# Gate rows of the first layer's join: stored and spread by broadcast loads instead of f32 TensorE products, with a new order

## The chip, the cores and the metric

One Trainium2 chip, the same program on all 8 of its cores. The metric is the device time of the slowest core in microseconds. The eight cores work on different tokens with shared weights and don't exchange data.

## What is computed

A two-layer backbone over 12 blocks of 128 tokens (six segments of 256 tokens) and a width of 1024 per core. The reference, cut to what matters here:

```python
for l in range(DEPTH):
    sh_c, sc_c, g_c = jnp.split(cond_ctx @ ada_w[l] + ada_b[l], 3, axis=-1)
    sh_l, sc_l, g_l = jnp.split(cond_lat @ ada_w[l] + ada_b[l], 3, axis=-1)
    h_c = rms_norm(x_c, norm_w[l]) * (1.0 + sc_c) + sh_c
    h_l = rms_norm(x_l, norm_w[l]) * (1.0 + sc_l) + sh_l
    ...   # layer 0: even_mixer (gated scans, 8 heads), layer 1: odd_mixer (retention, 8 heads)
    x_c = x_c + g_c * out_c
    x_l = x_l + g_l * out_l
y_prompt = rms_norm(x_c, final_norm_w)
y_sample = rms_norm(x_l, final_norm_w)
```

The gate `g` is a row of 1024 numbers per condition. In the residual it multiplies every token row, so the row must stand on all 128 partitions. A core needs two such rows in each layer: that of segment 0 (blocks 0 to 7) and that of segment 4 (blocks 8 to 11).

## The kernel before

**Stages.** Loads and the modulation of layer 0 (to about 60 us), layer 0's six head periods (to about 317 us), the join of the layers (to about 382 us), layer 1's eight heads (to about 610 us), the last output projection and norm.

**Layer 0 and the join run by an order written out by hand**: `ORDER` holds for each engine a list of short names, and each engine's program walks through its list in order; the waits on semaphores are worked out from the names. A name is a letter and indices: `h` and `H` transposes of the normed input into hT for layer 0 and 1 (token quarter q, chunk); `q k a b g v l y z` input projections of a head (8 products of 512 columns each, v 16 of 256, y and z one of 512), `m` columns or rows of the modulation (m04 and m05 are the two halves of layer 0's gate rows, m0 to m3 of index 1 those of layer 1), `n` the gate row spread over partitions; `L X M` logarithm, exponentials and scaled keys of head p, quarter q, direction d (`E C A B` are GpSimd's share); `T` keys turned, `S` scores and their mask, `K` key-value products and the chain of states, `O` outputs and their gating, `R` their group norm; `J` a half block of layer 0's output projection (line 758) and on VectorE its multiply by the gate row (line 1558), `Y` the residual of a block (line 1567) and its norm statistics, `N` the normed block. On GpSimd `W V Q Z w` are loads of weights: Q0 and Q1 the two halves of w_o, Z05 the piece of ada_w for m05, w0 and w1 layer 1's first head weights (w_h).

**Banks.** The eight PSUM banks are handed out in turn by TensorE's list: an item's bank is its place in the list modulo 8, and it waits until the item eight places ahead has been read out.

**Gate rows.** TensorE computes m04 and m05 as rows [6, 512] in PSUM, VectorE adds the bias rows and writes `grow` [6, 1024] (line 1462). Four units `n` (c = 0, 1 for the segments 0 and 4, hf = 0, 1 for the halves) then spread a row over 128 partitions: one f32 product of a one-hot column against `grow` (line 744), and one ScalarE copy into `gbc0[c]` (line 1063). VectorE's first J multiply waits for these copies. Layer 1 does the same with memory: `gates1` on SyncE stores `grow` to six rows of the output y that are written over later (line 2045), waits, and loads two of them with a partition broadcast into `gbc1` (line 2050).

**SyncE's queue at the join**, in order: two state stores of head pair 5, four x blocks for the residual (line 2020, they wait for the last M on VectorE), a table (line 2087), four states of layer 1 (line 2039), cosT and sinT (lines 2091 and 2092, after m05), two state stores, then in turn the store of a finished block x1 (line 2025) and the load of the next x block into the freed one of four buffers.

Of the kernel before, what the change touches and what calls it, by code (L numbers as in the profile page):

```python
# [93 lines left out]
def gate0(n, q, d):  # L94
# [13 lines left out]
        O120 S2100 R110 K200 K210 T201 v20 K211 R100 g320 b30 v25 S2010 T220 a32 K201 b32 T221 S2210 q30 m13 K220 R120 y40 K221 S2200 O210 O200 q31 g410 q32
        g300 S3000 g310 T300 z41 v24 O220 v23 k40 T311 S3110 R210 z40 S3010 R200 K311 T301 k41 q40 S3100 T310 y42 g420 K300 v22 S3200 g400 K310 T321 K301 y41
        q42 z42 T320 R220 K321 k42 O310 q41 S3210 K320 O300 v34 T400 v35 y50 S4001 O320 v30 z50 k50 v31 S4111 T411 S4000 y52 g421 S4110 K400 S4010 v32 T421  # L110
        S4011 k52 K411 T420 K421 z52 v33 T401 z51 R300 S4210 q50 S4211 K420 R320 y51 S4201 T410 q52 K401 g401 R310 S4200 K410 q51 S4101 S4100 O421 g411 g521
        O420 O411 g511 T520 S5200 O410 S5201 O401 k51 m04 R420 R411 K520 S5210 T521 O400 g500 S5211 g510 g520 K521 T511 g501 S5001 S5110 S5111 O521 O520 R421
        m05 R521 S5010 T501 S5100 R410 K511 S5000 R520 n11 T500 n10 R401 T510 K500 S5101 K501 S5011 n01 K510 J81 R400 J80 J91 O500 J90 R500 O501 Ja1 O511 O510
        Ja0 R501 Jb1 Jb0 n00 J01 J00 J10 R511 J11 R510 J20 J21 H23 J31 H25 J30 J41 J40 J50 J51 H20 J60 H01 H24 H26 H07 H00 J61 J70 J71 H22 H03 H06 H27 H21 H04
        H02 H05 H17 H16 H13 H15 H12 H10 H11 H14
# [93 lines left out]
def build_program(debug=False):  # L209
# [40 lines left out]
    with ExitStack() as st:  # L250
# [2012 lines left out]
```

## Time and profile before

| | us |
|---|---|
| median of 3 runs | 673.26 (673.13 to 675.22) |
| profiled execution | 674.5 |
| its span, slowest core (core 1) | 673.0 |
| spans of the eight cores | 667.6 to 673.0 |
| TensorE busy | 600.0 (89%) |
| ScalarE busy | 478.7 (71%) |
| VectorE busy | 446.7 (66%) |
| GpSimd busy | 244.2 (36%) |

All times in the rows are those of core 1 from its span's start, unless said otherwise. Line numbers are those of the kernel before. PE is TensorE, DVE VectorE, ACT ScalarE, POOL GpSimd, SP SyncE. The tiles P, S, X, Y, O are PSUM banks; `mem` is one large tile in SBUF that holds most buffers, so a row is told by its line rather than by its tile.

### The profile page before, as it was taken

To read this page: it belongs to the slowest core of one execution; us is meant where nothing else is said; L and a number is where in the kernel's file an instruction comes from. 1 tells how busy PE (TensorE), PEld (TensorE's weight loads), DVE (VectorE), ACT (ScalarE), POOL (GpSimd) and SP (SyncE) were. 2 spreads that over 40 slices of the span, in tenths; PEclk is the share of its full clock that TensorE was granted. 3 is DMA by queue.
4 is the path that set the end of the run, shared out by engine and by line. 5 is a ranking of instruction groups with operands and counts; after the bars stand their busy time and mean duration, and the time that the engine had idled before them with its cause. 6 is when DMAs were issued, how large, how long until landed. Compare 5 with 4: busy or idle time off the path is not lost.

```text
span 673.0 us, 14183 instructions; the slowest of 8 cores (667.6 to 673.0 us)
## 1 busy us (share of the span) xinstructions
PE 600.0 (89%) x4528; PEld 358.1 (53%) x4528; DVE 446.7 (66%) x777; ACT 478.7 (71%) x842; POOL 244.2 (36%) x302
## 2 busy tenths in 40 slices
PE   0019999999999899999999699999999999997994
PEld 0017565666655576554544457464755646454442
DVE  0304658879998898886589924564756557476776
ACT  1607999998889889885475725766767566575685
POOL 6000134466765534546320003233141323304374
PEclk9999999999999999996999899999999999998898
DMA  7999335055643620539978564231534217227344
GB/s 204 208 170 229 62 63 111 18 119 103 120 92 69 107 57 2 121 79 192 277 252 227 114 108 79 56 81 34 122 60 107 48 57 142 59 76 230 130 168 177
DMA packets 41796, 79.56 MB, mean 118 GB/s; under 512 B 3534, under 2 KB 28778, under 8 KB 38908
## 3 DMA queue, kind: packets, MB, share of 16 engines
q0 software_dynamic: 7408, 40.16, 32.5%
q1 hardware_dynamic: 34316, 38.50, 18.1%
q8 instruction: 38, 0.62, 0.4%
q14 instruction: 34, 0.28, 0.1%
HBM read 90.47 MB, written 22.04 MB: 167 GB/s over the span
## 4 chain that ended last, share of the span: by engine, by line
PE 69%; ACT 10%; DMA 8%; DVE 6%; issue 5%; POOL 1%; DVEq 0%; ACTq 0%; another core or an unknown queue 0%; POOLq 0%; SPq 0%
PE P L622 19%; DMA mem<-ada_w 7%; PE P L804 6%; PE P L758 4%; PE S L622 3%; PE O L622 3%; PE Y L758 2%; PE O L898 2%; PE X L622 2%; PE X L758 2%; PE S L876 2%; PE Y L864 1%; DMA mem<-x 1%; PE O L901 1%; PE X L638 1%
## 5 line engine op out<-in xcount | busy, mean ns | idle before, releaser
L622 PE MATMUL P<-hT,mem 128*128 128x512 bf16 x736 | 170.8, 379 | 3.5 <-ACT mem L1214 2.0
L622 PEld LDWEIGHTS P<-hT,mem 128*128 128x128 bf16 x736 | 70.3, 98 | 81.9 <-issue 7.1
L1915 POOL TENSOR_TENSOR mem<-mem 128x512 bf16<-128x512 f32 x24 | 27.8, 1156 | 140.8 <-ACT mem L1253 134.4
L1812 POOL TENSOR_TENSOR xe<-mem,zero 128x8 f32<-128x8 f32 x36 | 11.2, 321 | 116.0 <-DVE mem L1473 115.9
L1473 DVE TENSOR_TENSOR_SCAN mem<-consts_sb,mem 128x516 f32<-128x516 f32 x36 | 49.9, 1387 | 4.1 <-DVE mem L1471 0.5
L1635 DVE TENSOR_TENSOR mem<-P,mem 128x512 bf16<-128x512 f32 x32 | 21.8, 683 | 38.0 <-PE P L622 38.0
L804 PE MATMUL P<-mem,hT 128*128 128x256 bf16 x384 | 45.3, 273 | 0.2 <-DVE mem L1638 0.2
L622 PE MATMUL S<-hT,mem 128*128 128x512 bf16 x176 | 40.8, 379 | 0.0
L1657 DVE TENSOR_TENSOR mem<-S,mem 128x512 bf16<-128x512 f32 x48 | 32.7, 684 | 11.6 <-PE S L876 11.4
L804 PEld LDWEIGHTS P<-mem,hT 128*128 128x128 bf16 x384 | 37.5, 98 | 5.3 <-issue 0.7
L1885 POOL TENSOR_TENSOR ogT<-ogT,mem 128x512 bf16<-128x512 bf16 x24 | 29.6, 1235 | 27.9 <-ACT mem L1164 23.0
L1649 DVE TENSOR_TENSOR mem<-X,mem 128x512 bf16<-128x512 f32 x32 | 22.1, 691 | 23.1 <-PE X L827 22.9
L576 PE MATMUL O<-scondT,mem 128*128 128x6 bf16 x160 | 5.0, 172 | 33.5 <-DMA mem<-ada_w 33.5
L758 PE MATMUL P<-mem,ogT 128*128 128x512 bf16 x144 | 34.8, 391 | 0.0
L1868 POOL TENSOR_TENSOR mem<-mem 128x512 bf16<-128x512 f32 x24 | 26.5, 1108 | 22.6 <-DVE mem L1528 22.5
L1906 POOL TENSOR_TENSOR mem<-mem 128x1024 bf16<-128x1024 bf16 x16 | 34.0, 2147 | 0.1
L622 PE MATMUL O<-hT,mem 128*128 128x512 bf16 x144 | 33.7, 379 | 0.2 <-ACT mem L1079 0.2
L1690 DVE SCALAR_TENSOR_TENSOR ogT<-O,colsA,mem 128x512 bf16<-128x512 f32 x24 | 18.0, 750 | 21.4 <-POOL mem L1915 21.4
L1229 ACT ACTIVATE mem<-Y,wtok 128x512 bf16<-128x512 f32 x32 | 20.2, 683 | 16.7 <-PE Y L844 16.7
L1494 DVE SCALAR_TENSOR_TENSOR mem<-mem 128x512 bf16<-128x512 f32 x36 | 26.6, 738 | 6.7 <-ACT mem L1127 2.9
L1243 ACT ACTIVATE mem<-O 128x512 bf16<-128x512 f32 x24 | 14.2, 591 | 22.9 <-PE S L912 16.2
L1206 ACT CAST mem<-P 128x512 bf16<-128x512 f32 x24 | 14.1, 586 | 20.4 <-PE P L804 20.4
(398 smaller groups left out, 1525.4 us busy)
## 6 DMA issues: line engine op xcount, KB each, us to landing
mem<-ada_w POOLq DMA_DIRECT2D x12, 1024.0 KB, 12.7
y<-mem SPq DMA_DIRECT2D x14, 512.0 KB, 4.2
mem<-x POOLq DMA_DIRECT2D x3, 2048.0 KB, 20.3
mem<-w_h POOLq DMA_DIRECT2D x6, 1024.0 KB, 11.0
mem<-x SPq DMA_DIRECT2D x12, 512.0 KB, 5.9
mem<-w_h POOLq DMA_DIRECT2D x8, 768.0 KB, 8.6
mem<-w_v POOLq DMA_DIRECT2D x8, 512.0 KB, 8.5
mem<-w_o POOLq DMA_DIRECT2D x4, 1024.0 KB, 12.7
```

The lines of the kernel that those rows point to most:

```text
L622: mm = eng.matmul(bank[:, :], lhsT=W[:, kc, c0:c0 + 128], rhs=hT[:, kc, tok0:tok0 + 512], start=kc == 0, stop=kc == 7)
L758: mm = eng.matmul(bank[:, :], lhsT=ogT[:, ch, b * 128:(b + 1) * 128], rhs=Wo[hf][:, ch, :], start=ch == 0, stop=ch == 7)
L804: mm = eng.matmul(bank[:, j * 256:(j + 1) * 256], lhsT=hT[:, kc, (b0 + j) * 128:(b0 + j + 1) * 128], rhs=Wv1[g % 2][:, kc, :], start=kc == ...
L1473: eng.tensor_tensor_scan(out=lx[d][q], data0=starts, data1=lx[d][q], initial=0.0, op0=ALU.mult, op1=ALU.add if (d == 0) == (p < 4) else AL ...
L1494: eng.scalar_tensor_tensor(out=qt[d][q], in0=Ep[ix % 2], scalar=BIG, in1=qr[q], op0=ALU.min, op1=ALU.mult)
L1635: eng.tensor_tensor(out=xbf1[i % 2], in0=bank[:, :], in1=sinb[:, c:c + 512], op=ALU.mult).then_inc(*d_t2.up(key))
L1649: eng.tensor_tensor(out=dst, in0=RB[:, :], in1=t1_t, op=ALU.add).then_inc(*d_q.up(key))
L1657: eng.tensor_tensor(out=P1[n % 4].rearrange("p a t -> p (a t)"), in0=S[n % 2][:, :], in1=Dm[h % 2].rearrange("p a t -> p (a t)"), op=ALU.m ...
L1868: eng.tensor_tensor(out=Sn1[d][:, b0:b0 + 4, :], in0=U1[d][:, b0 + d:b0 + d + 4, :], in1=ge1[:, 8 * d + b0:8 * d + b0 + 4].unsqueeze(2).to ...
L1885: eng.tensor_tensor(out=og, in0=og, in1=rr[Ra.index(e) % 2], op=ALU.mult).then_inc(*g_r.up(e))
L1906: eng.tensor_tensor(out=qd[d].rearrange("p (s t) -> p s t", t=256), in0=q1[h % 2][:, 0:1024].rearrange("p (s t) -> p s t", t=256), in1=Er[ ...
L1915: eng.tensor_tensor(out=rs1, in0=r1[n % 2], in1=gates(h)[:, p * 512:(p + 1) * 512], op=ALU.mult).then_inc(*g_w.up((h, p)))
```

## The change

The four `n` units leave TensorE's and ScalarE's lists. A new function `gates0` on SyncE stores `grow` after m04 and m05 have been added, waits for the store and for the last q, k, g unit of head pair 4 (whose weights lie where gbc0 goes), and loads the two rows with a partition broadcast, that of segment 4 first. It is called after the four x blocks, the table and the states of layer 1, and ahead of cosT, sinT and the last state stores. VectorE's J multiply waits for these loads, the reload of the bias row waits for the store in place of the `n` units. The lists of all four engines are new from their first item on. The diff, cut to its core:

```diff
-        kinds = "qabvgklyzmn"
+        kinds = "qabvgklyzm"
...
-        st_gr = line("st_gate_rows", ["g"], 16)
+        st_gr = line("st_gate_rows", [0, "g"], 16)
+        ld_gb0 = [line("ld_gate0_%d" % c, ["g"], 16) for c in range(2)]
...
-                elif u[0] == "n":
-                    pe.wait_ge(*d_u0.at(("m", 0, 5)))
-                    mm = gate_row(u[1], u[2], bank)
...
-            def gate_row(c, hf, bank):
-                return eng.matmul(bank[:, :], lhsT=consts[0:NSEG, C_ID + 4 * c:C_ID + 4 * c + 1].to_broadcast([NSEG, 128]),
-                                  rhs=grow[:, hf * 512:(hf + 1) * 512], start=True, stop=True)
...
-                if u[0] == "n":
-                    act.wait_ge(*p_u0.at(last0([x for x in units0(4) if x[0] in "qkg"])))
-                    eng.copy(out=gbc0[n][:, u[2] * 512:(u[2] + 1) * 512], in_=bank[:, :]).then_inc(*a_u0.up(u))
...
-                dve.wait_ge(*a_u0.at(("n", 0 if b < 8 else 1, hf)))
+                dve.wait_ge(*ld_gb0[0 if b < 8 else 1].end())
...
+            def gates0():
+
+                for hf in range(2):
+                    sp.wait_ge(*d_u0.at(("m", 0, 4 + hf)))
+                eng.dma_start(out=y_d[512:512 + NSEG, :], in_=grow).then_inc(*st_gr.up(0))
+                sp.wait_ge(*st_gr.at(0))
+                sp.wait_ge(*p_u0.at(last0([x for x in units0(4) if x[0] in "qkg"])))
+                for c in (1, 0):
+                    eng.dma_start(out=gbc0[c], in_=y_d[512 + 4 * c, :].partition_broadcast(128)).then_inc(*ld_gb0[c].up("g"))
+
             def gates1():
...
+                for c in range(2):
+                    sp.wait_ge(*ld_gb0[c].end())
                 sp.wait_ge(*d_gr.at((1, 5)))
...
                     for h in range(2):
                         state1_in(h)
+                    gates0()
                     sp.wait_ge(*p_u0.at(("m", 0, 5)))
                     eng.dma_start(out=cosb, in_=cos_d[:, 0:1024]).then_inc(*ld_cs.up("c"))
...
-            sp.wait_ge(*p_u0.at(last0([("n", c, hf) for c in range(2) for hf in range(2)])))
+            sp.wait_ge(*st_gr.at(0))
```

The lists around the seam, TensorE and VectorE before and after:

```
PE before:  m04 R420 R411 K520 S5210 T521 O400 g500 S5211 g510 g520 K521 T511 g501 S5001 S5110 S5111 O521 O520 R421
            m05 R521 S5010 T501 S5100 R410 K511 S5000 R520 n11 T500 n10 R401 T510 K500 S5101 K501 S5011 n01 K510 J81 R400 J80 J91
            O500 J90 R500 O501 Ja1 O511 O510 Ja0 R501 Jb1 Jb0 n00 J01 J00 J10 ...
PE after:   m04 T520 T521 S5211 O400 S5200 K520 O401 T511 K521 R420 S5111 S5210 g500 g520 R421 K511 O520 S5110 g510 g501 T500
            T501 S5100 O521 S5010 R520 m05 T510 K500 R521 K501 R401 S5011 S5000 S5001 S5101 K510 J80 J90 R400 O501 J81 J91 R501 Ja1 Ja0
            O500 R500 Jb0 R410 Jb1 O510 J00 J01 J11 J10 ...
DVE before: M511 m04 K520 M501 S5210 O400 M500 K521 S5211 S5110 S5001 S5111 M510 O521 O520 m05 S5100 S5010 S5000 K511 K501
            S5011 K500 S5101 J80 J81 K510 Y8 J91 N8 J90 Y9 O501 Ja1 ...
DVE after:  M511 m04 S5211 S5200 O400 K520 M501 K521 O401 S5210 S5111 M500 M510 S5110 K511 O520 S5100 O521 S5010 m05 K500 K501
            K510 S5001 S5011 S5000 O501 S5101 J80 J81 Y8 J90 J91 Y9 Ja1 Ja0 N8 O500 Ya ...
ACT before: X500 g500 T511 g510 g520 g501 X510 O521 O520 A50 ...
ACT after:  ... T520 R411 O400 T521 X501 A50 T511 R420 O401 X500 X510 R421 g500 g520 O520 g510 T500 g501 ...
POOL before: ... E501 R310 A52 Z05 E511 E510 E500 R411 K520 K521 R420 A50 Q1 R421 B50 R521 R520 K511 w0 R410 R401 w1 ...
POOL after:  ... E511 E501 Q0 E510 R411 A50 Z05 K520 K521 B50 Q1 R420 R421 K511 R520 R521 K500 w1 K501 K510 R400 w0 ...
```

## Rows read from the trace of the kernel before

**Rows 1.** The page's part 4: the chain that ended last, shares by engine.
```profile
PE 69%; ACT 10%; DMA 8%; DVE 6%; issue 5%; POOL 1%; DVEq 0%; ACTq 0%; another core or an unknown queue 0%; POOLq 0%; SPq 0%
```
**Rows 2.** Busy time by stretch; columns in the first line.
```profile
core 1: us, PE busy (x) PEld busy (x) DVE busy (x) ACT busy (x) POOL busy (x), PEclk, DMA share, GB/s
100.00:300.00 200.00, 195.47 (x1763) 122.34 (x1760) 173.97 (x305) 181.44 (x300) 109.63 (x178) 1.00 0.42 83
300.00:324.00 24.00, 24.00 (x163) 11.38 (x161) 12.31 (x26) 14.23 (x25) 14.45 (x19) 0.72 0.85 176
324.00:350.00 26.00, 26.00 (x163) 13.02 (x162) 21.38 (x30) 15.61 (x33) 6.64 (x6) 1.00 0.88 274
350.00:375.00 25.00, 21.70 (x136) 11.56 (x135) 23.93 (x31) 13.84 (x31) 1.96 (x2) 0.97 0.67 190
```
**Rows 3.** The chain in order of time, 296 to 400: start, us, what.
```profile
307.76 1.05 PE S L744 x2
...
309.27 2.00 PE X L744 x2
...
317.27 3.52 PE Y L758 x8
...
323.65 1.73 PE O L758 x8
...
352.54 9.19 DMA mem<-x
```
**Rows 4.** Busy time in slices of 2.5 us, columns as in Rows 2.
```profile
310.00:312.50 2.50, 2.50 (x15) 0.83 (x13) 0.00 (x0) 2.12 (x4) 2.48 (x4) 0.50 0.90 193
...
322.50:325.00 2.50, 2.50 (x13) 1.08 (x11) 1.10 (x2) 0.76 (x2) 1.16 (x1) 1.00 1.00 206
```
**Rows 5.** Timeline of DVE: start, us, line, op, tiles, count, idle before.
```profile
303.41 0.68 DVE L1495 SCALAR_TENSOR_TENSOR mem<-mem 128x512 bf16<-128x512 f32 x1
...
305.33 0.67 DVE L1462 TENSOR_TENSOR mem<-O,mem 6x512 f32<-6x512 f32 x1
306.42 0.69 DVE L1536 TENSOR_TENSOR mem<-Y,consts_sb 128x512 bf16<-128x512 f32 x1 [0.42 <-PE Y L688]
...
323.90 0.69 DVE L1558 TENSOR_TENSOR mem<-P,mem 128x512 f32<-128x512 f32 x1 [5.17 <-PE P L758]
...
325.11 1.69 DVE L1528 SCALAR_TENSOR_TENSOR mem<-mem,X 128x128 f32<-128x128 f32 x4
...
382.52 0.69 DVE L1635 TENSOR_TENSOR mem<-P,mem 128x512 bf16<-128x512 f32 x1 [0.38 <-PE P L622]
```
**Rows 6.** Timelines of PE (m04) and ACT (the exponentials of X510).
```profile
286.65 1.90 PE L581 MATMUL Y<-mem,scondT 128*6 128x512 bf16 x8
...
301.47 0.63 ACT L1126 ACTIVATE mem<-mem 128x512 f32<-128x512 f32 x1
```
**Rows 7.** Timeline of SyncE's DMA issues at the join and in layer 1.
```profile
304.16 1.96 SPq L2020 DMA_DIRECT2D mem<-x  x4
...
306.75 2.36 SPq L2039 DMA_DIRECT2D mem<-s0r  x4
...
583.85 0.30 SPq L2045 DMA_DIRECT2D y<-mem  x1
585.78 0.84 SPq L2050 DMA_DIRECT2D mem<-y  x2
```
**Rows 8.** DMA issues in short stretches: KB, median to landing; last core 0's L2020.
```profile
mem<-x SPq DMA_DIRECT2D x1, 512.0 KB, 20.2
...
mem<-s0r SPq DMA_DIRECT2D x2, 64.0 KB, 23.6
...
mem<-cosT SPq DMA_DIRECT2D x1, 512.0 KB, 23.1
...
mem<-ada_w POOLq DMA_DIRECT2D x1, 1024.0 KB, 8.7
...
mem<-y SPq DMA_DIRECT2D x2, 512.0 KB, 4.5
...
DMA to landing us min/median/max: 4.5/6.5/11.3
```

More of the change, by code:

```diff
@@ L108 @@
[L108 to L115, printed above, removed]
+        h20 h22 h25 h21 h26 h24 h04 h23 h00 h03 h01 h27 h05 h07 h06 h02 b02 a02 v05 v04 a00 g020 b00 v00 q00 h13 h12 h11 h17 h15 v01 b10 h16 h14 h10 l40 q02
@@ L116 @@
+        T501 S5100 O521 S5010 R520 m05 T510 K500 R521 K501 R401 S5011 S5000 S5001 S5101 K510 J80 J90 R400 O501 J81 J91 R501 Ja1 Ja0 O500 O511 R500 Jb0 R410
+        Jb1 O510 J00 J01 J11 J10 R511 J20 H25 J21 H26 R510 H22 J31 H27 J30 H21 J41 J40 J51 J50 H24 J60 J61 J71 J70 H05 H00 H20 H07 H03 H02 H06 H23 H01 H04 H16
+        H15 H14 H11 H13 H12 H10 H17
     """,
     "ACT": """
-        h26 h22 h00 h20 h02 h04 h24 h06 a02 v05 L020 v00 s5 s6 s7 s4 e1 a00 b00 v04 q00 g020 b02 h12 h14 h10 h16 L001 L000 L021 g100 b01 q01 X001 L011 X000
@@ L128 @@
+        A42 v30 X410 q52 T421 v33 X520 T420 v35 k52 R320 T401 R300 g411 g401 T410 R310 k51 X521 y51 L511 O421 O411 O420 g511 g521 L510 q51 X511 A52 O410 v32
+        T520 R411 O400 T521 X501 A50 T511 R420 O401 X500 X510 R421 g500 g520 O520 g510 T500 g501 T501 O521 R520 R521 T510 R401 R400 O501 R501 Y8 O500 Y9 O511
+        R500 Ya O510 Yb R410 Y0 R511 Y1 H22 R510 Y2 H26 Y3 Y4 Y5 Y6 H00 H24 H20 Y7 H04 H02 H06 H14 H16 H12 H10
     """,
     "DVE": """
-        h25 h27 h21 h23 h03 h01 h07 h05 X020 c4 c6 c7 c5 h15 h11 h13 h17 X001 X000 X021 M001 M000 X011 X010 M011 M021 X101 m10 S0010 X100 X111 M020 M010 S0000
@@ L135 @@
-        X520 S4210 S4211 K420 S4201 X521 K401 X500 S4200 K410 S4101 O421 S4100 X501 M520 O411 O420 X511 S5200 X510 M521 S5201 O410 O401 M511 m04 K520 M501
-        S5210 O400 M500 K521 S5211 S5110 S5001 S5111 M510 O521 O520 m05 S5100 S5010 S5000 K511 K501 S5011 K500 S5101 J80 J81 K510 Y8 J91 N8 J90 Y9 O501 Ja1
-        O500 Ja0 Ya O511 O510 N9 Jb1 Jb0 Yb J01 Na J00 Y0 J10 Nb J11 Y1 N0 J20 J21 H23 Y2 H25 J31 N1 J30 Y3 N2 J41 J40 N3 Y4 J50 J51 Y5 J60 N4 H07 H01 J61 Y6
-        N5 J70 J71 Y7 N6 H03 H27 N7 H21 H05 H17 H13 H15 H11
+        h25 h21 h23 h27 h07 h03 h01 h05 c5 c6 c4 c7 X021 h13 h17 h15 h11 X001 X000 M001 X020 M000 X011 M011 X100 m10 M021 S0000 S0010 X010 X101 K011 M010 X111
@@ new lines @@
+        K400 X521 M410 K421 K420 K411 S4201 S4101 S4200 K410 S4210 K401 O421 O411 O420 M520 X511 S4100 S5201 M521 X510 O410 M511 m04 S5211 S5200 O400 K520
+        M501 K521 O401 S5210 S5111 M500 M510 S5110 K511 O520 S5100 O521 S5010 m05 K500 K501 K510 S5001 S5011 S5000 O501 S5101 J80 J81 Y8 J90 J91 Y9 Ja1 Ja0 N8
+        O500 Ya O511 Jb0 Jb1 N9 Yb J00 O510 J01 Na Y0 Nb J11 J10 Y1 N0 H25 J20 J21 Y2 N1 H27 J31 H21 J30 Y3 J41 N2 J40 Y4 N3 J51 J50 Y5 J60 N4 J61 Y6 J71 N5
+        J70 N6 Y7 H05 H07 H03 N7 H01 H23 H15 H11 H17 H13
```

52 lines of the change are left out of this document (27 added, 25 removed).

## The prediction

> **What bounds the kernel now.** I read the chain of work that ended last first: TensorE carries 69% of the span [rows 1]. The table of stretches then says where it does not. From 100 to 300 us TensorE is busy almost without a gap (195.5 of 200). From 300 to 324 us it is busy all the time too, but at a mean granted clock of 0.72; from 324 to 375 us VectorE is the fullest engine, 21.38 of 26 us and then 23.93 of 25, and the DMA engines are busy 0.85, 0.88 and 0.67 of the three stretches [rows 2]. The changed units lie on the seam between these two limits, in what I call the join: 24 half-block output products (J), their multiply by the gate row (line 1558), the residual (Y), the second norm (N) and the transposes (H), until layer 1 begins with the first rotary multiply, line 1635, at 382.5 us [rows 5].
>
> The chain through the seam: three of the four f32 products stand in it before the first J, 1.05 us and twice 2.00 us (a second one like that at 309.27 begins at 314.71), the fourth at 338.86, 1.05 again; the first J took 3.52 us where a later one takes 1.73 [rows 3]. The clock rows explain the factor of two: 0.50 (1.2 GHz, the lower of the two levels) in the stretch after the first two products, and in all up to 322.5 us, then 1.00 again [rows 4]. TensorE had no gap there; what ran ahead of the fall was the f32 work. Past 350 us the chain leaves TensorE: it goes by way of a wait for an x block, 9.19 us [rows 3], and VectorE.
>
> **What the change removes.** Per gate row half one f32 product (two records) and one ScalarE copy. On TensorE ahead of the first J: 1.05 + 2.00 + 2.00 = 5.05 us. Between the first f32 product (307.8) and the first J (317.3) lie 9.5 us; without the products 4.5 us are left, most of them at half clock. At full clock I take 3.0 of them (a J costs 3.5 against 1.7 us at half clock, the small items here about half as much again), and one statistics product (R410) is moved behind: the first J starts at about **310.5**, 6.8 us earlier, if the clock stays up. J81, R400 and J80, then J90 follow at full clock, so the lead grows to some 9 us by the third J. The fourth product (1.05 us) and its clean neighbours lie where VectorE limits: worth nothing. ScalarE is not the limit there: its copies are worth nothing.
>
> **What VectorE then allows.** VectorE works in order. In the new order its work between the add of m05 (the second half of the gate rows, 305.3 us now [rows 5]) and the first gate multiply is three carry chains of four (1.7 us each [rows 5], K500, K501, K510), four masks and one gating of 0.6 to 0.7 us each (a mask is listed at 0.69 and overlaps the next a little): 8.1 us. m05 itself stands 1.9 us later than now, since T500, K511, R520, S5010, T501, S5100 were put ahead of it and S5001 behind, so its add ends near 307.9 us and VectorE would be ready for J80 at **316**, against 323.9 now [rows 5]. K510 (1.7) and O501 (0.7) move from behind the first multiply to ahead of it: 2.4 us less work in the join.
>
> **What is added: the trip of the gate rows through memory.** SyncE stores 24 KB, waits for that, loads two broadcasts of 512 KB, and VectorE's first multiply waits for the first of them. Layer 1 already does the same with quiet queues: store issued at 583.85, loads issued at 585.78, landed after a median 4.5 us [rows 7, 8]. That is 1.9 + 4.0 to 5.0 = 6 to 7 us, and gives gates at 307.9 + 6.5 = 314.4, before VectorE wants them. But the queue is not quiet. SyncE issues ahead of it four x blocks (2 MB), a table (386 KB) and four states (64 KB each) [rows 7]. Of these a 64 KB state now lands 23.6 us after its issue, the last x block 20.2 us, cosT 23.1 us [rows 8]: what stands late in SyncE's queue waits for what stands ahead.
>
> How long in the new order? The x loads are released by the last M on VectorE, M510, now at 303.4 us, with the loads at 304.2 [rows 5, 7]. It waits for X510 on ScalarE, which now runs at 301.5, behind five gate activations and a table load [rows 6]. The new order puts X510 ahead of g500, g520, g510 and g501. From m04 on TensorE (286.65 now [rows 6]; 1.4 us earlier in the new order by the items ahead of it) ScalarE has 8.3 us of work to the end of X510, which gives 294.8, and two VectorE operations later the x loads start at about **296.3**, 7.9 us earlier than now. Beside them run half of the last ada_w load (8.7 us alone [rows 8]), now issued near 291, and the w_o load after g501; the two w_h loads of 768 KB, which now run beside the x loads, come behind K500 and R400 and so mostly later. Now it takes from 304.2 to 330.4 (306.75 + 23.6), 26 us, to pass x, table and states next to 1 MB of w_o and 1.5 MB of w_h. With one w_o and the rest of ada_w in place of these I scale to 17 to 21 us: passed at 313 to 317. The store is issued at 307.9, lands then, and the first gate row follows in 4 to 7 us (w_h shares the engines): first gate at **317 to 324, taken 320.5**. That is where the multiply starts. Cover and price: VectorE covers the trip until 316; beyond this each us is a us of stopped VectorE, and TensorE is stopped behind it after eight banks, about 321.
>
> The second broadcast is for blocks 0 to 7, first needed four J pairs later: hidden. cosT and sinT, two state stores and the x1 stores stand behind the trip on SyncE's queue; cosT is needed at 382, the first x1 store only after the first residual. The reload of the bias row now waits for the store only: nothing. The waits added in layer 1 ask for loads long done: nothing. ScalarE and GpSimd get no step for the gates; GpSimd's order moves ada_w m05 behind A50 (two us later, needed 4 us after it lands) and w_o half 0 behind v32: covered by 17 us of TensorE work, by little.
>
> **The sum.** Now: first multiply 323.9, rotary 382.5: 58.6 us. New: 58.6 - 2.4 (work moved ahead) - 0 to 4.6 (VectorE's idle time from 324 to 350 [rows 2], where it waits for TensorE, now up to eight units ahead; I take 2, since part goes to waits for the norm statistics and the x loads) = 54.2. 320.5 + 54.2 = 374.7, 7.8 us earlier. Against this I set 2 us for TensorE's lower clock after the stop and for 1 MB more traffic while the DMA engines are 0.88 busy: **5.8 us gained**. Layer 1 is as long as before. The profiled execution lasted 674.5 us (span 673.0), 1.2 over the median of 673.26; so 668.7 for it, and **667.5 us** as the median.
>
> The searched order ahead of 290 us I price at nothing, with bounds: TensorE idles 4.5 us between 100 and 300, so it can give back at most that, and I allow as much loss.
>
> **A rule against my number.** The rows show that a small transfer late in SyncE's queue lands 20 us late. The Trainium skill (DMA: Bandwidth & Descriptors, section Queues, rings and completion order) says that a copy is split over at most 16 rings, each consumed in order, and that completion is not first in, first out for the issuing engine. By that rule six rows on few rings could land once their own rings are drained, well before the slowest x block. The trace shows a state of 64 KB as late as the x block ahead of it, so I keep the late landing and count the early one as rival A.
>
> **Rivals.**
> A. The store lands early (its rings drain first, or the backlog is gone; on core 0 all x blocks land within 11.3 us [rows 8]). First gate by 316, VectorE never stops: 316 + 54.2 = 370.2, gain 12.3; less what TensorE and the x stream allow, about 10: **663 us**. Chance 0.15.
> B. Slower: the backlog is as now. If the store takes cosT's 23.1 us, it lands at 331, the first gate at 336, and the join ends at 336 + 54 = 390, 8 us late: **681 us**. The point of decision is a first gate at 328.3 (382.5 - 54.2). A milder form, gate at 332, gives **677**. For it: DMA 0.85 busy over 300 to 324 [rows 2], and a store that must wait for loads issued before it. Against it: these loads start 8 us earlier. Chance 0.17.
> C. The x stream sets the pace: four buffers, each stored, reloaded and normed; the chain shows 9.19 us for one such load [rows 3]. Then the stage gains nothing after its start, with a gate at 324: within 2 us of now, **673**. Chance 0.13.
> D. The new order loses ahead of the join (a late w_o, m05's ada_w behind it, a worse fit of the heads): 3 to 5 us, which eats the gain or a little more: **674 to 677**. Chance 0.10.
> The forecast, a gain of 3 to 9 us, has the remaining 0.45.
>
> **How the numbers follow.** About 0.3% (2 us) is what can be told from no change. Faster: forecast 0.45 and A 0.15: 0.60. Slower: B 0.17 and most of D, 0.08: 0.25. Within: 0.15. The range leaves out one in ten on each side: low 661 (A with an order ahead of the join that gains 2 us more), high 678 (B in its milder form).
>
> **What would show it.** Right: no f32 product left; granted clock 1.00 from 307 to 320; x loads issued near 296; first J on TensorE near 310.5; a stop of VectorE ahead of its first line 1558 that ends with a DMA, at about 320; first line 1635 near 376.5. Wrong: a first gate before 316 or after 328; a stop that ends with an x load; line 1635 early but the end not; a shift already at m04.

## The result: slower, and outside the range

Before, in the comparison runs: 673.66 us (median of four). The change: **683.15 us**, the median of four runs (680.37, 682.39, 683.92 and 758.57). The ratio of the change to the kernel before is **1.0117, interval 1.0091 to 1.0143**. Forecast were 667.5 us and a range of 661 to 678. The profiled execution took 682.39 us, 680.9 of them on its slowest core, which all readings here are of unless another is named. Any of these kernels now and then runs with a lower TensorE clock on some of the cores and takes longer; such executions (here the one of 758.57 us) are in no ratio, median or count of runs below.

In the changed kernel the first gate multiply is line 1549, the residual 1558, an output product 752, the first rotary multiply 1626, the store of the gate rows 2036 and their broadcast loads 2040. The multiply by the gate row was line 1558 before, and is again in e5, e9, e12 and e15 below; "first multiply" always means the first of these.

The page's part 4, the chain by engine, which answers to [rows 1]: TensorE and DMA have grown, ScalarE has shrunk.

```profile
PE 74%; DMA 10%; DVE 6%; issue 4%; ACT 4%; POOL 0%; DVEq 0%; ACTq 0%; SPq 0%; POOLq 0%
```

Busy time by stretch, then in slices of 5 us (columns: each engine's busy time, granted clock, DMA share, GB/s):

```profile
core 2: us, PE busy (x) PEld busy (x) DVE busy (x) ACT busy (x) POOL busy (x), PEclk, DMA share, GB/s
300.00:324.00 24.00, 21.45 (x181) 11.45 (x181) 13.76 (x29) 13.79 (x23) 14.71 (x15) 1.00 0.95 209
324.00:350.00 26.00, 15.23 (x91) 7.99 (x90) 13.46 (x18) 9.20 (x21) 2.32 (x2) 0.74 0.82 232
...
320.00:325.00 5.00, 4.58 (x22) 1.86 (x19) 0.00 (x0) 1.32 (x2) 0.99 (x2) 1.00 0.97 185
325.00:330.00 5.00, 0.00 (x0) 0.00 (x0) 0.00 (x0) 0.00 (x0) 0.78 (x1) 0.75 0.76 163
330.00:335.00 5.00, 0.00 (x0) 0.00 (x0) 0.48 (x1) 0.00 (x0) 0.00 (x0) 0.50 0.76 195
```

Against [rows 2], the first stretch is what the change was made for: granted clock 1.00 where it was 0.72, and 181 TensorE entries in 24 us instead of 163. The second has lost it all: from 325 to 334.5 us no engine but GpSimd computes, VectorE does 13.46 us of work in 26 where it did 21.38, and the clock falls to 0.50 behind the stop. The DMA engines were busy 0.95 of the first stretch, and it is a DMA that the stop turns out to wait for.

The chain in order of time (start, us, what) and VectorE's timeline name the stop:

```profile
308.62 21.47 DMA y<-mem
330.16 4.05 DMA mem<-y
...
335.35 3.57 PE O L752 x8
```

```profile
300.20 0.69 DVE L1485 SCALAR_TENSOR_TENSOR mem<-mem 128x512 bf16<-128x512 f32 x1 [0.65 <-PE Y L686]
300.81 0.68 DVE L1486 SCALAR_TENSOR_TENSOR mem<-mem 128x512 bf16<-128x512 f32 x1
...
307.87 0.68 DVE L1453 TENSOR_TENSOR mem<-P,mem 6x512 f32<-6x512 f32 x1 [0.35 <-PE P L582]
...
318.91 0.68 DVE L1527 TENSOR_TENSOR mem<-P,consts_sb 128x512 bf16<-128x512 f32 x1
334.52 0.69 DVE L1549 TENSOR_TENSOR mem<-O,mem 128x512 f32<-128x512 f32 x1 [14.93 <-DMA mem<-y]
```

The gate rows are complete at 308.6 us (line 1453). VectorE has done all it may do by 319.6, and then waits 14.93 us for a load from y. Before, the first multiply stood at 323.90 [rows 5]; now it is at 334.52. The load took only 4.05 us. The store ahead of it, 24 KB, took 21.47 (21.0 to 23.5 on the eight cores).

SyncE's timeline, and the landings of what was issued from 300 to 310 us (KB, median us to landing), say what it stood behind:

```profile
301.57 2.55 SPq L2011 DMA_DIRECT2D mem<-x  x4
304.16 0.45 SPq L2090 DMA_DIRECT2D mem<-consts  x1
304.65 2.49 SPq L2030 DMA_DIRECT2D mem<-s0r  x4
308.62 0.30 SPq L2036 DMA_DIRECT2D y<-mem  x1
330.16 0.80 SPq L2040 DMA_DIRECT2D mem<-y  x2
```

```profile
mem<-x SPq DMA_DIRECT2D x4, 512.0 KB, 8.3
mem<-w_o POOLq DMA_DIRECT2D x1, 1024.0 KB, 14.8
mem<-consts SPq DMA_DIRECT2D x1, 386.0 KB, 21.4
mem<-s0r SPq DMA_DIRECT2D x4, 64.0 KB, 23.4
```

The table took 21.4 us, the states 23.4, the store behind them 21.5: the pattern of [rows 8], at the same price. TensorE's timeline shows its share: first J at 312.19, and a stop of 10.77 us once its banks are full, with the next J at half clock (3.57 us against 1.89).

```profile
312.19 1.89 PE L752 MATMUL O<-mem,ogT 128*128 128x512 bf16 x8 [0.40 <-issue]
...
319.02 1.89 PE L752 MATMUL Y<-mem,ogT 128*128 128x512 bf16 x8 [2.01 <-DMA mem<-w_o]
...
335.35 3.57 PE L752 MATMUL O<-mem,ogT 128*128 128x512 bf16 x8 [10.77 <-DVE mem L1549]
```

The rotary begins at 390.7 us (382.5 before), and from there to the end of the span pass 290.2 us (290.5 before). The first multiply is 10.6 us late, of which 2.4 come back in a join that is 56.2 us long instead of 58.6 and 0.3 behind it: 7.9 us, the difference of the spans (680.9 and 673.0).

### The profile page after: what moved, and what is told of

It is laid out like the page before. It is cut to its first block, busy times and chain, and to the rows that moved or that the text cites. A ratio compares the mean times of both kernels' runs of the same rounds, so it can differ in the third digit from the quotient of the medians.

```text
span 680.9 us, 14140 instructions; the slowest of 8 cores (674.2 to 680.9 us)
## 1 busy us (share of the span) xinstructions
PE 594.9 (87%) x4520; PEld 358.2 (53%) x4520; DVE 448.3 (66%) x777; ACT 473.8 (70%) x836; POOL 243.1 (36%) x302
## 4 chain that ended last, share of the span: by engine, by line
PE 74%; DMA 10%; DVE 6%; issue 4%; ACT 4%; POOL 0%; DVEq 0%; ACTq 0%; SPq 0%; POOLq 0%
PE P L623 22%; DMA mem<-ada_w 6%; PE P L798 6%; PE O L623 5%; PE P L752 4%; PE S L623 4%; DMA y<-mem 3%; PE X L623 3%; PE Y L623 2%; PE O L892 2%; PE Y L752 2%; PE S L870 2%; PE X L752 2%; PE Y L858 1%; PE P L639 1%
## 5 line engine op out<-in xcount | busy, mean ns | idle before, releaser
L623 PE MATMUL P<-hT,mem 128*128 128x512 bf16 x752 | 175.7, 381 | 2.3 <-ACT mem L1205 2.0
L623 PEld LDWEIGHTS P<-hT,mem 128*128 128x128 bf16 x752 | 72.1, 98 | 82.8 <-issue 8.0
L1906 POOL TENSOR_TENSOR mem<-mem 128x512 bf16<-128x512 f32 x24 | 27.8, 1156 | 140.8 <-ACT mem L1244 134.4
L1876 POOL TENSOR_TENSOR ogT<-ogT,mem 128x512 bf16<-128x512 bf16 x24 | 32.0, 1336 | 57.4 <-ACT mem L1155 57.2
L1464 DVE TENSOR_TENSOR_SCAN mem<-consts_sb,mem 128x516 f32<-128x516 f32 x36 | 47.3, 1315 | 3.7
L1626 DVE TENSOR_TENSOR mem<-P,mem 128x512 bf16<-128x512 f32 x32 | 21.9, 683 | 37.6 <-PE P L623 37.6
L1803 POOL TENSOR_TENSOR xe<-mem,zero 128x8 f32<-128x8 f32 x36 | 9.6, 277 | 100.6 <-DVE mem L1464 100.6
L1004 ACT ACTIVATE mem<-mem 128x1024 bf16<-128x1024 f32 x17 | 17.9, 1056 | 26.7 <-DVE mem L1558 25.0
L1485 DVE SCALAR_TENSOR_TENSOR mem<-mem 128x512 bf16<-128x512 f32 x36 | 29.1, 809 | 7.7 <-ACT mem L1118 4.2
L1220 ACT ACTIVATE mem<-Y,wtok 128x512 bf16<-128x512 f32 x32 | 20.2, 684 | 17.0 <-PE Y L838 17.0
L1234 ACT ACTIVATE mem<-O 128x512 bf16<-128x512 f32 x24 | 14.2, 591 | 22.7 <-PE S L906 15.9
L1810 POOL TENSOR_SCALAR mem<-mem,lbt 128x512 f32<-128x512 f32 x24 | 23.5, 980 | 17.4 <-ACT mem L1102 17.2
L623 PE MATMUL S<-hT,mem 128*128 128x512 bf16 x120 | 27.9, 379 | 1.7 <-ACT hT L1041 1.0
## 6 DMA issues: line engine op xcount, KB each, us to landing
mem<-ada_w POOLq DMA_DIRECT2D x12, 1024.0 KB, 13.9
```

The lines of the kernel that those rows point to most:

```text
L623: mm = eng.matmul(bank[:, :], lhsT=W[:, kc, c0:c0 + 128], rhs=hT[:, kc, tok0:tok0 + 512], start=kc == 0, stop=kc == 7)
L1464: eng.tensor_tensor_scan(out=lx[d][q], data0=starts, data1=lx[d][q], initial=0.0, op0=ALU.mult, op1=ALU.add if (d == 0) == (p < 4) else AL ...
L1485: eng.scalar_tensor_tensor(out=qt[d][q], in0=Ep[ix % 2], scalar=BIG, in1=qr[q], op0=ALU.min, op1=ALU.mult)
L1626: eng.tensor_tensor(out=xbf1[i % 2], in0=bank[:, :], in1=sinb[:, c:c + 512], op=ALU.mult).then_inc(*d_t2.up(key))
L1810: eng.tensor_scalar(out=kr[d][q], in0=kr[d][q], scalar1=lbt[:, 16 + p:17 + p], scalar2=lbt[:, 4 + p:5 + p], op0=ALU.mult, op1=ALU.add).the ...
L1876: eng.tensor_tensor(out=og, in0=og, in1=rr[Ra.index(e) % 2], op=ALU.mult).then_inc(*g_r.up(e))
```

## The experiments

My theory after this reading: the loss is the store's place in SyncE's queue, behind 2.6 MB of that queue's own loads. The rivals: the new order alone costs it; or the DMA engines are simply full and the place doesn't matter; or a wait other than that of the gates sets the end.

### One part alone

**e1: the new order, with the f32 products put back.** TensorE's list gets its `n` entries again, ScalarE its copies; nothing goes through memory.

```diff
 PE:
-... m05 T510 K500 R521 K501 ... S5101 K510 J80 ... Jb1 O510 J00
+... m05 T510 n11 K500 R521 n10 K501 ... S5101 K510 n01 J80 ... Jb1 n00 O510 J00
```

> The new order with the four f32 products and their copies put back (gate rows not stored, no trip): m05's add is followed by the products, two before the last keys of head pair 5, one before J80, one after Jb1. It isolates the order. Trip theory (all of the loss is VectorE's wait for the stored gate rows, which end behind SyncE's earlier loads): the order alone is about neutral, 670 to 676, granted clock 0.5 again after the products, first gate multiply near 320 to 324. Order theory (the searched order itself lost the time): 680 to 684.

Measured: 674.6 us (seven runs), 1.003 [1.0008, 1.0051]. So with the products in it the order costs 0.3%, some 2 us; the loss to be explained is 1.17%. On most cores the first multiply stands at 323 to 327 us. The products bring the low clock back (slices of core 6):

```profile
310.00:315.00 5.00, 5.00 (x34) 1.89 (x32) 2.43 (x7) 3.37 (x6) 2.94 (x3) 0.66 1.05 197
315.00:320.00 5.00, 5.00 (x34) 2.50 (x33) 2.56 (x7) 0.89 (x2) 3.56 (x5) 0.50 0.94 213
```

**e2: the trip through memory, in the order of before** (its four lists, less the `n` entries).

> The trip through memory with the order of before, the four products only taken out of the lists. Trip theory: x loads at 304, the store at 309 to 310, landed at 330 to 332, first gate at 334 to 337, 680 to 686, as slow as the change. Order theory: the trip is harmless here, 665 to 672.

Measured: 683.4 us (three runs), 1.0155 [1.0114, 1.0197]. The trip alone makes the whole loss. (1.0155 and the 1.003 of e1 don't add up to the change's 1.0117; the intervals of e2 and of the change overlap.) The chain on its slowest core, then a slice of its busy times:

```profile
307.64 20.96 DMA y<-mem
...
328.72 5.16 DMA mem<-y
```

```profile
310.00:315.00 5.00, 5.00 (x40) 2.72 (x39) 2.94 (x8) 1.19 (x3) 4.81 (x7) 0.50 0.99 286
```

The slice shows something that the prediction didn't allow for: this kernel has no gate-row product, and the clock is 0.50 all the same (0.50 to 0.81 on the eight cores). In the five microseconds before, TensorE was busy for 2.28 us only.

### The suspected cost, taken away or moved

**e3: the gate rows don't wait for the trip.** The two broadcast loads take the bias rows from `ada_b` and are issued some 25 us early, so the gate leaves out the product of condition and weights; the store and SyncE's wait for it stay. `gates_early` is called behind the first load of the bias row.

```diff
-                for c in (1, 0):
-                    eng.dma_start(out=gbc0[c], in_=y_d[512 + 4 * c, :].partition_broadcast(128))...
+            def gates_early():
+                for c in (1, 0):
+                    eng.dma_start(out=gbc0[c], in_=ada_b_d[0, 2048:3072].partition_broadcast(128))...
```

> As the changed kernel, but the two broadcast loads take the bias rows of layer 0 and are issued some 25 us early, without a wait for the gate rows (the residual's gate is left wrong: the product of condition and weights is missing from it); the store stays. So the wait is gone and the traffic stays. Trip theory: first gate multiply at 319 to 320 (right after the mask that ran ahead of the wait at 318.9), join ended at 375, 14 to 16 us less than the changed kernel: 666 to 669. Traffic theory (1 MB more in the busy stretch costs it): 679 to 683. Order theory: 678 to 683.

Measured: 674.6 us (eight runs), 1.0023 [1.0002, 1.0044]. Of the loss of 1.17% 0.94 come back, but not the gain on top that I expected. On its slowest core VectorE doesn't stop for the gates:

```profile
320.13 0.68 DVE L1549 TENSOR_TENSOR mem<-O,mem 128x512 f32<-128x512 f32 x1
...
322.92 1.23 DVE L1558 TENSOR_TENSOR mem<-mem 128x1024 f32<-128x1024 f32 x1 [0.17 <-DVE mem L1549]
```

Yet the first finished block, ready at 324.2 us, is stored at 335.66, because SyncE itself stands in its wait for the store from 309.4 to 332.2:

```profile
309.11 0.30 SPq L2036 DMA_DIRECT2D y<-mem  x1
332.24 0.34 SPq L2099 DMA_DIRECT2D mem<-cosT  x1
...
335.66 1.44 SPq L2016 DMA_DIRECT2D y<-mem  x2
```

A buffer of x is free for the next block only when its x1 store has landed, so stores that begin 11.5 us after their block is done set the pace of the join (on the eight cores the first x1 store is at 327.5 to 335.7 us, and the rotary 50 to 53 us behind it, however early the first multiply was). This is a second cost of the change, and one that I had priced at nothing ("the first x1 store only after the first residual"): true, but the residual came before the queue was free.

**e4: the trip ahead of the x loads** in SyncE's program.

```diff
+                    gates0()
                     for b in last_blocks[0:4]:
                         x_in(b)
...
-                    gates0()
```

> As the changed kernel, but SyncE does the trip ahead of the four x loads, the table and the states. Trip theory with the queue as the cause: the store issued at 308.6 lands in 2 us, the loads are issued at 310.6, the first gate is there at 315 to 317; the x loads start at 311.5 instead of 301.6, the first lands at 319 to 321, so the first residual waits for an x block by a few us at most: 668 to 674. If the store is late because all DMA engines are busy, whichever queue it stands in (w_o and w_h through GpSimd's queue), it lands only at 318 to 322 and the time is 676 to 682.

Measured: 681.7 us (three), 1.013 [1.0089, 1.0172]. SyncE and VectorE on its slowest core:

```profile
308.55 0.29 SPq L2036 DMA_DIRECT2D y<-mem  x1
313.95 1.33 SPq L2040 DMA_DIRECT2D mem<-y  x2
315.37 2.08 SPq L2011 DMA_DIRECT2D mem<-x  x4
...
318.17 11.44 SPq L2030 DMA_DIRECT2D mem<-s0r  x4
...
336.60 4.00 SPq L2016 DMA_DIRECT2D y<-mem  x1
```

```profile
324.55 0.69 DVE L1549 TENSOR_TENSOR mem<-O,mem 128x512 f32<-128x512 f32 x1 [5.04 <-DMA mem<-y]
...
334.09 1.23 DVE L1558 TENSOR_TENSOR mem<-mem 128x1024 f32<-128x1024 f32 x1 [8.25 <-DMA mem<-x]
```

The store lands in 5.4 us (3.6 to 5.4 on the eight cores): taking it out from behind the queue's own loads takes 16 us off, with the same w_o load beside it. But the x loads leave at 315.4, so the gate that came 10 us sooner is paid for by a residual that waits 8.25 us for x. My expectation (668 to 674) missed because it held the x loads to be early enough. Whichever of the two comes second in this queue is late.

**e5: the trip on ScalarE's queue.** `G0` (store) and `G1` (wait, two loads) are put into ScalarE's list.

```diff
 ACT:
-... R520 R521 T510 R401 R400 ...
+... R520 G0 R521 T510 R401 G1 R400 ...
```

> As the changed kernel, but ScalarE issues the store (between R520 and R521) and the two loads (after R401), on its own hardware queue; SyncE's queue has no trip and no wait. Queue theory (the store was late because it stands behind SyncE's own x, table and state loads): it lands 5 to 7 us after 308.6, the gates come at 319 to 322, SyncE is free for the first x1 store at 325 to 327, and the join ends some 52 us after that store, as in every kernel run so far: rotary at 377 to 380, total 665 to 670. Bandwidth theory (the DMA engines are busy, the queue doesn't matter): store landed at 322 or later, gates at 328, 676 to 682.

Measured: 678.5 us (three), 1.0078 [1.0054, 1.0103]. The chain on its slowest core:

```profile
309.82 7.54 DMA y<-mem
...
317.42 14.41 DMA mem<-y
```

The store takes 7.5 us from another queue (7.1 to 8.2 on the eight cores), next to the same load traffic, as the queue theory had it; but the total isn't its 665 to 670, because now each broadcast load needs 14.4 us instead of 4.05, as it shares the engines with the x blocks, the table, cosT and sinT, which SyncE, no longer held up by the trip, has issued ahead of them. So the rival "full engines" holds too, as a second part of the delay.

**e7: both w_h loads behind everything** in GpSimd's list (`w1`, `w0` last).

> As the changed kernel, but GpSimd issues the two w_h loads (768 KB each) at the end of its list, after all gatings of layer 0, and so behind the first multiplies. If GpSimd's traffic holds the store up, it lands 6 to 9 us earlier (321 to 324 instead of 330), and the total falls by as much, to 674 to 677. If only SyncE's own earlier loads do, it lands where it did, 680 to 683.

Measured: 679.7 us (two runs), 1.0092 [1.0059, 1.0125]. SyncE on core 2:

```profile
311.10 0.30 SPq L2034 DMA_DIRECT2D y<-mem  x1
323.58 0.80 SPq L2038 DMA_DIRECT2D mem<-y  x2
```

The store lands in 12.5 us instead of 21.5 with 1.5 MB less beside it (11.0 to 12.9 on the eight cores), 19.5 us after the x loads began at 304.05. That is the landing that I expected, but not the total (674 to 677). The first x1 store stands at 323 to 331 us, as early as before, but from there to the rotary pass 57 to 60 us where it is 51 to 54 in the kernel before: the loads now fall into the join.

**e8: the trip behind the x loads, but ahead of the table and the states.**

> As the changed kernel, but the trip is issued after the four x loads and ahead of the table and the four states. Queue theory: the store lands when the last x load does, at 320 to 322 instead of 330, the gates come at 325 to 327, first x1 store at 328 to 330, total 672 to 676. If the queue's order doesn't matter: as the changed kernel, 680 to 684.

A single run, 679.5 us, above the 672 to 676 expected and too little for a comparison. The store takes 8.2 to 15.9 us on the eight cores. Core 0 is late (first multiply 334.1, rotary 389.9), all others have the multiply at 322 to 329 and the rotary at 382 to 387. It is the slowest core that counts.

### Is the f32 form to blame?

**e6: e1 with the gate rows kept in bf16**, so that each product is one pass.

```diff
-lhsT=consts[0:NSEG, C_ID + 4 * c:C_ID + 4 * c + 1].to_broadcast([NSEG, 128]), rhs=grow[...]
+lhsT=identb[0:NSEG, 4 * c:4 * c + 1].to_broadcast([NSEG, 128]), rhs=growb[...]
```

> The new order with the products back (as e1), but the gate rows written as bf16 and multiplied as bf16 by a bf16 one-hot column; only their rounding differs. No trip. Clock theory (the f32 products take TensorE's clock to 0.5): granted clock stays 1.00 from 308 to 325, each product takes some 0.3 us, the first J starts at 312 to 314 instead of 319, the first x1 store is issued at 324 to 327, the total is 665 to 670, 5 to 8 us under e1. If the clock falls for another reason (the small products of head pair 5), it is 0.5 here too and the gain on e1 is under 3 us.

Measured: 673.1 us (eight runs), 0.9991 [0.9971, 1.0012]: no change from before, and 0.4% below e1, with intervals that just touch; expected were 665 to 670. The first multiply comes at 320 to 323, the first x1 store at 323 to 326, but from there to the rotary pass 53 to 59 us. And the clock fell all the same (slices of core 2):

```profile
310.00:315.00 5.00, 3.93 (x43) 2.67 (x44) 2.65 (x8) 3.42 (x8) 3.87 (x5) 0.56 0.98 172
315.00:320.00 5.00, 5.00 (x23) 2.16 (x23) 2.49 (x5) 0.57 (x2) 3.00 (x3) 0.75 0.97 195
```

The prediction supposed that the f32 products brought the clock down. It falls with bf16 products too, and in e2 without any.

### Traffic out of the way

A table, four states, cosT and sinT are loaded at the join's start but not needed before its end or layer 1. **The side move** takes them from there and issues them with the last x loads; **w1 late** takes the first w_h load out of GpSimd's list and issues it behind layer 0.

```diff
-                    eng.dma_start(out=c1[:, :], in_=c1_d[:, :]).then_inc(*ld_c1.up("c"))
-                    for h in range(2):
-                        state1_in(h)
...
+                if i == NB - 4:
+                    eng.dma_start(out=c1[:, :], in_=c1_d[:, :]).then_inc(*ld_c1.up("c"))
+                    for h in range(2):
+                        state1_in(h)
...
```

**e9: the kernel before with the side move.**

> The kernel before, with one thing moved: SyncE's loads of the table, of two states, of cosT and sinT (1.67 MB, none needed before layer 1) are issued behind the last x load instead of ahead of the join. Traffic theory (the join's end is set by the bytes that the DMA engines must move from 302 on, not by TensorE): the last of the first x blocks and w_h land earlier, the first x1 stores and reloads run undisturbed, rotary at 375 to 378 instead of 379 to 384, total 667 to 671. TensorE theory (the seam is set by the products until 317): 672 to 675. If the late loads themselves hold up the start of layer 1: above 675.

Measured: 673.3 us (ten runs), 0.999 [0.9973, 1.0008]. With the products in place, a quieter queue is worth nothing.

**e10 and e14: bf16 products, side move, w1 late** (the same program twice).

> As e6 (new order, bf16 gate products, no trip), with the side loads behind the last x load and the second w_h load (768 KB, for head 1) behind the last transposes. Traffic theory: what e6 gave back between the first x1 store and the rotary (53 to 59 us where before has 51 to 54) is kept now: rotary at 373 to 376, total 664 to 668. If the pace of that stretch is VectorE's: 671 to 674, as e6.

> e10 once more, since all of its runs fell among the disturbed ones (four cores with a clock of 0.94 from 100 to 300 us, ahead of everything that was changed). Its undisturbed cores had the rotary at 374.9 to 379.1 and spans of 663 to 667. So, if the f32 form of the products and not their being there is what costs: 667 to 671, level with e12. If only the trip takes the cost away: 672 to 675.

e10 has no run that can be compared, and e14 one: 670.62 us. It lies below before and beside e12 and e15 (below), but one run is no interval.

**e11: the change with the side move.**

> The changed kernel with the side loads behind the last x load, so that the store stands behind the four x blocks only, and nothing but w_o and w_h runs beside the gate loads. Traffic theory: the store lands at 319 to 322, gates at 324 to 326, first x1 store 327 to 330, the stretch after it 50 to 52 us, total 668 to 673. If only the queue's order counts: the same gates, but a stretch of 53 as before the move, 673 to 676.

Measured: 677.1 us (six runs), 1.0061 [1.0036, 1.0086]: half of the loss is gone, but the 668 to 673 expected weren't reached. The store is now behind the four x blocks only and takes 8.4 to 13.9 us on the eight cores. The chain on core 6, the slowest:

```profile
308.44 13.87 DMA y<-mem
322.38 7.10 DMA mem<-y
```

**e12 and e15: trip on ScalarE's queue, side move, w1 late** (the same program twice).

> As e5 (trip on ScalarE's queue), with the side loads behind the last x load and the second w_h load behind the last transposes. Traffic theory: the store lands 5 to 7 us after 309 as in e5, the gate loads take 6 to 9 us instead of 14, so gates at 322 to 325, first x1 store at 326 to 328, total 666 to 671. If it doesn't help (the gate loads share the engines with x and w_h all the same): 675 to 679 as e5.

> e12 once more in five rounds, beside e13 and e14 on one chip, to have its distance to the kernel before with a narrow interval: 669 to 672, a ratio of 0.993 to 0.997.

Measured: 669.7 us, 0.9944 [0.9913, 0.9975], and 669.2 us, **0.9923 [0.9901, 0.9945]** (four runs each). This version beats both kernels. The slowest core of e15, ScalarE's, then VectorE's timeline:

```profile
307.64 0.56 ACTq L1326 DMA_DIRECT2D y<-mem  x1
...
314.32 1.70 ACTq L1331 DMA_DIRECT2D mem<-y  x2
```

```profile
318.25 0.75 DVE L1545 SCALAR_TENSOR_TENSOR ogT<-X,colsA,mem 128x512 bf16<-128x512 f32 x1 [3.39 <-ACT mem L1142]
...
320.58 0.69 DVE L1558 TENSOR_TENSOR mem<-O,mem 128x512 f32<-128x512 f32 x1 [0.98 <-DMA mem<-y]
```

The first multiply stands at 320.58 and the wait for the gate is down from 14.93 to 0.98 us; the rotary follows at 376.6. These are the times forecast for the change (320.5 and 376.5), but another path leads to them, so they don't bear the forecast out. The slices of the same core show full clock (two other cores have 0.67 and 0.82 from 310 to 315), next to DMA engines that are as full as ever:

```profile
310.00:315.00 5.00, 4.07 (x31) 2.13 (x32) 3.92 (x10) 1.47 (x3) 4.86 (x5) 1.00 0.95 200
315.00:320.00 5.00, 3.46 (x28) 1.98 (x27) 1.35 (x2) 1.80 (x3) 3.60 (x5) 1.00 0.94 190
```

**e13: e15's counterpart with the f32 products** (e1, side move, w1 late).

> The new order with the f32 products (as e1) and with the side loads behind the last x load and the second w_h load behind the last transposes: the same relief for the DMA engines as e12, but the gates still come from TensorE. It gives what the removal of the products is worth once the traffic is out of the way. If the products are what then holds the join: first J at 319 as in e1, first x1 store at 327 to 332, total 672 to 676, 3 us or more over e12. If the relief alone made e12's gain: 668 to 671, as e12.

Measured: 675.5 us (six runs), 1.0022 [1.0, 1.0043]. So the relief alone didn't make the gain. The difference to e15 is what the trip on ScalarE's queue is worth in place of f32 products, once the traffic is out of the way: (1.0022 - 0.9923) x 673.5 = **6.7 us**, between 4.6 and 8.7 if the two intervals' halves are added as squares. Which of the two reliefs, the side move or w1 late, made the step from e5 to e12 isn't separated, and the single run of e14 leaves open that bf16 products would do as well as the trip.

| version | ratio to before | first multiply | first x1 store | rotary |
|---|---|---|---|---|
| before | 1 | 320–324 | 328–331 | 379–384 |
| change | 1.0117 | 331–336 | 334–339 | 386–391 |
| e2 trip, old order | 1.0155 | 329–334 | 337–342 | 387–394 |
| e4 trip ahead of x | 1.013 | 315–325 | 328–337 | 383–391 |
| e7 w_h late | 1.0092 | 320–328 | 323–331 | 381–391 |
| e5 trip on ScalarE's queue | 1.0078 | 327–332 | 330–335 | 384–389 |
| e11 side move | 1.0061 | 323–331 | 325–333 | 378–386 |
| e1 products, new order | 1.003 | 323–330 | 326–332 | 379–386 |
| e3 gates free | 1.0023 | 316–323 | 327–336 | 378–389 |
| e13 products, side move, w1 late | 1.0022 | 324–328 | 327–331 | 379–388 |
| e9 before, side move | 0.999 | 318–324 | 326–331 | 377–384 |
| e15 | 0.9923 | 317.6–321.4 | 320–324 | 373–377.5 |

(us, lowest and highest of the eight cores.) Read the columns of the first x1 store and of the rotary, not that of the first multiply: in most of them the rotary follows the **first x1 store** by 50 to 55 us (up to 57 in e1 and e13 and 59 in e6, which have products in the new order, and 57 to 60 in e7, whose weights load in the join), and the end follows the rotary by 287 to 290.5. The first multiply alone misleads: e3 and e4 have it on some cores as early as e15, and their ratios are 0.010 and 0.021 above e15's.

## Why the prediction was wrong, step by step

**The bound** was read rightly: in the first stretch TensorE at a low clock, in the next VectorE. The path from first multiply to rotary was put at 54.2 + 2 = 56.2 us; measured 390.7 - 334.52 = 56.2, and 54.5 to 56.2 on the eight cores. The three terms of it (2.4, 2 and 2 us) weren't measured one by one, so the match of the sum is no proof of each.

**What the removal frees.** First J forecast at 310.5, measured at 312.19; granted clock 1.00, as forecast, but not for the reason given: without the products in the old order (e2) the clock fell as before, so the new order has its part in it. VectorE ready for J80: forecast 316, measured 319.6, because its last gating waited 2.85 us for ScalarE, which had itself stood 4.07 us waiting for a statistics product behind the first two J, a wait that I hadn't costed; harmless here, but in e15 the same wait (3.39 us) is longer than the one for the gates. Worth of the whole: 5.8 us forecast, 6.7 measured by e13 against e15. That these are close is in part luck: the forecast took 3.4 us from a first multiply earlier than before and the rest from a shorter join, whereas from e13 to e15 the first multiply comes 7.7 us earlier on the slowest cores (328.3 and 320.6).

**The store's issue**: forecast 307.9, measured 308.62.

**The failed step is the store's landing**: "passed at 313 to 317", measured 330.1. It has two terms. The x loads start at 301.57 instead of 296.3, 5.3 us late: X510 on ScalarE ended at 298.1, not at the 294.8 that I had counted, which is 3.3 of it. The other 2.0 are on VectorE: another pair of M operations (M500, 298.27 to 299.55) stood ahead of M510's, and that one waited 0.65 us for TensorE (line 1485, 300.20); I had counted neither. And passing the queue took 330.1 - 301.6 = 28.5 us, where I had scaled 26 us down to 17 to 21 (mid 19) for the weights that would be loaded later: 9.5 us. 5.3 + 9.5 = 14.8 us on the landing. The loads of the gates then took 4.1 us, of the 4 to 7 forecast, which gives 1 back: the multiply is 14.0 us late, and the profiled execution 682.39 - 668.7 = 13.7.

Why was the scaling wrong? It took the w_h loads as gone from beside the x loads. They were issued at 312.6 and 318.8, only 1.0 and 4.2 us later than before (311.6 and 314.6), and with w_o they still fell into the same 28 us: they were moved by less than the passing time is long. The passing itself, before (core 1) and in the change (core 2), columns as above:

```profile
304.20:330.40 26.20, 26.20 (x168) 12.44 (x167) 13.78 (x29) 13.19 (x25) 15.21 (x15) 0.74 1.00 209
301.60:330.10 28.50, 20.43 (x175) 10.78 (x172) 12.36 (x27) 12.63 (x21) 15.87 (x16) 0.95 0.91 200
```

The DMA engines had 26.2 us of work in the first and 0.91 x 28.5 = 25.9 in the second, for 5.5 and 5.7 MB: nothing had become lighter. The share of 0.85 in [rows 2], which the prediction quotes, hides this, for it is a mean of 4.2 us at 0.17 and of full engines from then on. And bytes are a poor measure of a neighbour here: in the change's 28.5 us GpSimd's queue, with w_o and w_h, held the engines for 53.3% of their time with 2.64 MB, and the hardware queue, with all that SyncE loads, for 37.6% with 3.02 MB. e7 shows what their absence is worth: 12.5 us from issue to landing instead of 21.5. There the x loads began 19.5 us before the store landed: my 17 to 21 us were right for the traffic of e7, and the change doesn't have that traffic.

**The cover.** That VectorE has work until 316 and not beyond was stated, and that each us after it is a us of stopped VectorE. That held: it ended at 319.6, and the gates came at 334.2.

**"The first x1 store only after the first residual"**: the prediction put no cost on the x1 stores that stand behind the trip on SyncE's queue. That was wrong, though in the change itself it hardly showed, since the multiply was later still. e3 shows it: with the gates at hand and the queue blocked, the kernel was no faster than before (1.0023). That the blocked queue alone accounts for the gap between e3 and e15 is argued: e15 has the side move and w1 late too.

**The rivals.** B, "the backlog is as now", is what happened: it said landing 331, gate 336, end of the join 390 and 681 us; measured 330.1, 334.2, 390.7 and 682.4. It had 0.17. Its evidence was measured (three landings of [rows 8] at 20.2 to 23.6 us), mine was an extrapolation from it by two factors, neither of which had a row: that should have turned the chances round. The range's upper end was B "in its milder form" (677); B's own price, 681, was left outside, though nothing in the rows made the milder form the likelier one.

**Rival A and the rule behind it.** The runs bear out the late landing: behind the loads of its own queue the store landed last, 21.5 us, and ahead of them in 3.6 to 5.4 (e4). The Trainium skill (DMA: Bandwidth & Descriptors, section Queues, rings and completion order) has the two statements that fit: each DMA engine takes the descriptors of one ring in order, and between the rings of different issuers it goes round in turn. By the first the store waits out the loads ahead of it on every ring that it uses; by the second, the store of ScalarE's own queue need not, and e5 and e15 agree with 7.5 and 6.7 us beside engines 0.9 to 1.0 busy. What it says of completion out of order may be so, but it gave this store nothing.

**C and D**: C's mechanism (x sets the pace) is what the table suggests, through the x1 stores; its price, 673, is about where e3 (674.6) came out. D is bounded by e1: 0.5 to 3.4 us by the ratio's interval, with the products in the order; without them e2 against the change (1.0155 and 1.0117) shows no such loss.

What stays open: why the clock falls with bf16 products (e6) and with none (e2), whether e14's version is as good as e15's, and how the gap between e3 and e15 divides between the blocked queue and the reliefs.

## What to carry to other kernels

Before a value is sent through memory, list what its store stands behind on that queue, and take the passing time from the rows of the latest small transfer there; don't scale it down unless the competing loads are moved by more than that time. Where it can, put a small transfer on a critical path on a queue without a backlog, and the wait for it on an engine with nothing due behind it: here the 2.6 MB ahead of it, next to w_o and w_h, cost 16 us (21.5 against 5.4), and SyncE's wait for it held up the stores that pace the join. Then the two edits have to come together: relief of the traffic alone (e9) gave nothing, a queue of its own alone (e5) still lost 0.8%, both with the later w_h load gained 0.8%.

## What I had not expected of the hardware

- **An issue can take long.** SyncE's issue of four 64 KB loads took 11.44 us in e4 (above), where two broadcast loads, four x blocks and the table had been issued just ahead, and 2.49 in the change, where the two broadcast loads were missing. What stands behind an issue is then late by that too.
- **The same pair of broadcast loads** (512 KB each) took 4.05 us in the change, issued after all of the queue's own loads, 7.1 in e11, and 14.4 in e5 with the backlog in flight. It seems that the wait for the store, which cost so much, had also cleared the way for the loads.
- **The clock.** In the slice from 310 to 315 us the granted clock was 0.50 to 0.77 on every core of the kernel before and of e1, e6, e9, e13 and e14, all with gate-row products, f32 or bf16, in e1 with TensorE busy in all of it. In e2, without products in the old order, it was 0.50 to 0.81. Without products in the new order it was 1.00 on all eight cores of the change, although TensorE had gaps there, but 0.66 to 0.75 on five cores of e5 and 0.67 and 0.82 on two of e15. In the change it fell later, behind 10.77 us of no work at all, and the first J after it took 3.57 us.
